# Two token mixers as one stage each, with the next head's projections issued between the steps, and a gated merge in one stage

**Profile.** The page is one execution under the profiler, slowest core; times in us unless marked ns, Lnnn a source line. Parts: engine busy times, 40 slices in busy tenths (PEclk is TensorE's granted clock), DMA queues, the critical chain, the costliest instruction groups (busy, mean ns, idle before and its releaser), DMA issues. The chain is left out here.

```text
span 4793.9 us, 81962 instructions
## 1 busy us (share of the span) xinstructions
PE 3995.2 (83%) x34256; PEld 2657.1 (55%) x34256; DVE 1694.9 (35%) x4052; ACT 1046.1 (22%) x2328; POOL 142.2 (3%) x110
## 2 busy tenths in 40 slices
PE   5766768999879986999967767789998799779998
PEld 3554445777768843444345544457777688434443
DVE  1444444555532223111114354445555322231111
ACT  2222232333331110000022122223333221100000
POOL 0000000000000000111100000000000000001111
PEclk8888778999989997999978877799999899879999
DMA  5210000000012126999852000000000111369998
GB/s 209 105 40 30 15 31 31 18 5 16 3 46 79 56 88 265 399 397 393 331 207 93 21 30 31 16 32 17 5 16 3 66 70 45 136 265 396 396 395 307
DMA packets 78388, 611.75 MB, mean 128 GB/s; under 512 B 12756, under 2 KB 30164, under 8 KB 41444
## 3 DMA queue, kind: packets, MB, share of 16 engines
q1 hardware_dynamic: 65764, 583.88, 30.7%
q0 software_dynamic: 12288, 23.07, 2.2%
HBM read 581.19 MB, written 30.97 MB: 128 GB/s over the span
## 5 line engine op out<-in xcount | busy, mean ns | idle before, releaser
L2257 PE MATMUL ps<-expert_w,expert_xT 128*64 128x512 f32 x2048 | 457.7, 600 | 3.2 <-DVE expert_xT L2346 3.2
L1013 PE MATMUL ps<-merge_h_high,merge_w_high 128*128 128x320 f32 x768 | 264.3, 344 | 57.4 <-DVE merge_w_low L1050 57.4
L2257 PEld LDWEIGHTS ps<-expert_w,expert_xT 128*64 128x64 f32 x2048 | 142.3, 138 | 288.3 <-issue 284.3
L786 PE MATMUL ps<-w_da,hT 128*128 128x384 f32 x640 | 227.4, 520 | 30.7 <-PEq L128 30.7
L289 PE MATMUL ps<-hT,w_ml 128*128 128x320 f32 x768 | 229.5, 462 | 18.6 <-PEq L128 18.6
L1014 PE MATMUL ps<-merge_h_low,merge_w_high 128*128 128x320 f32 x768 | 242.3, 315 | 0.0
L1015 PE MATMUL ps<-merge_h_high,merge_w_low 128*128 128x320 f32 x768 | 241.9, 315 | 0.0
L2262 PE MATMUL ps<-expert_w,expert_xT 128*32 128x256 f32 x4096 | 234.3, 381 | 0.0
L2257 PE MATMUL ps<-expert_w,expert_hT_l 128*64 128x512 f32 x1024 | 226.8, 595 | 0.5 <-ACT expert_hT_l L2331 0.5
L1018 PE MATMUL ps<-yT,merge_w 128*128 128x320 f32 x768 | 222.2, 432 | 0.0
L1334 PE MATMUL ps<-hT,w_rw 128*128 128x320 f32 x640 | 210.6, 456 | 0.9 <-ACT rw_vt L1678 0.3
(11 more groups left out here) (420 smaller groups left out, 6951.0 us busy)
## 6 DMA issues: line engine op xcount, KB each, us to landing
expert_w<-in_w_expert SPq DMA_DIRECT2D x192, 2048.0 KB, 17.5
merge_w<-in_w_merge SPq DMA_DIRECT2D x16, 2304.0 KB, 8.7
w_mod_ring<-in_w_mod SPq DMA_DIRECT2D x32, 1024.0 KB, 6.6
w_mod_first<-in_w_mod SPq DMA_DIRECT2D x8, 2048.0 KB, 14.6
w_ml<-in_w_ml SPq DMA_DIRECT2D x8, 2048.0 KB, 7.5
w_da<-in_w_da SPq DMA_DIRECT2D x8, 1536.0 KB, 6.6
w_rw<-in_w_rw SPq DMA_DIRECT2D x8, 1536.0 KB, 6.9
w_out<-in_w_out SPq DMA_DIRECT2D x8, 1024.0 KB, 9.7
```

What stands on the lines that cost most here:

```text
L786: m = nc.tensor.matmul(g.ps[:, t, 0:3 * P], g.hT[:, k, tile(t)], w[:, k, :], start=k == 0, stop=k == KB - 1)
L1013: nc.tensor.matmul(bank, high[:, k], xh, start=q == 0 and k == 0, stop=False)
L2257: m = mm(g.ps[64 * n:64 * n + 64, bank, :], lhs, w[:, j, kk, 512 * n:512 * n + 512], start=first, stop=last)
```

**Old kernel.**

| | us |
|---|---|
| median of 3 runs | 4823.71 |
| the runs | 4793.15, 4827.94, 4823.71 |
| the profiled execution | 4795.7 |
| its span in the profile | 4793.9 |
| PE busy | 3995.2 (83%) |
| PE weight loads busy | 2657.1 (55%) |
| DVE busy | 1694.9 (35%) |
| ACT busy | 1046.1 (22%) |
| POOL busy | 142.2 (3%) |

**Task.**

```
u = h @ w_in                       # mLSTM, attention, RWKV and gate columns
y_ml = mlstm_branch(...)           # 4 heads of 128, two directions, chunks of 128 tokens
y_da = diff_attn_branch(...)       # 4 heads, two score maps each, values of 128
y_rw = rwkv_branch(...)
gates = sigmoid(u_gate)            # 3 branches x 1024 channels
merged = sum_b gates[b] * (y[b] @ w_branch[b])
x = x + g1 * (merged @ w_out)
```

**Change tried.** It does four things.

1. **mLSTM.** The four heads are one stage without a hardware loop. Head h+1's projections are cut into nine units (six groups of 320 columns, the key transposes, four tiles of values, one tile of values), and PE issues at most two of them per step of head h, in the gaps `beside(h, n, 0)` and `beside(h, n, 1)`; ScalarE takes each from PSUM at the same place in its own order. q, k, o, kv and the state are double. A third weight buffer is added and the weights of head 1 are fetched in `mlstm_gates`. Head h's norm is finished in the steps of head h+1. The square root and reciprocal become a power of -0.5 on GpSimd; `sigmoid` becomes a tanh with a second ScalarE instruction; the per-head copies of the gate scalars and rows are gone.
2. **Attention.** The same: one stage; half a tile's projection (4 matmuls) in each of two gaps of a step, one PSUM bank (7) for all of them; head h+1's norm and rotation on VectorE in head h's steps; norms by a power on GpSimd.
3. **Merge.** The split, the four pairs and the output product are one stage. Weights come in 24 pieces of 512 and 256 KB into six places. The split is made in halves that PE waits for one by one. `w_out` and part of the gate go into the places of merge weights that are no longer needed.
4. SP's order follows.

The core of the diff (the attention and merge parts follow the same pattern as what is shown):

```
@@ mlstm_gates, SP: behind the w_mod loads
+                sp.wait_ge(st.v_ready, 2)
+                sp.dma_start(g.w_ml[:], g.ins["w_ml"][l, 1]).then_inc(g.w_ml_loaded, 16)
@@ mlstm_heads, PE
-        head(0, True, True)
-        with nc.Fori(1, H - 1) as h:
-            head(h, False, True)
-        head(H - 1, False, False)
+                for N in range(H * NS):
+                    h, n = divmod(N, NS)
+                    if N + 1 < H * NS:
+                        scores(N + 1)
+                    beside(h, n, 0)
+                    pe.wait_ge(st.prob_ready, N + 1)
...
+                        m = nc.tensor.transpose(g.ps[:, 2, d * P:(d + 1) * P], prob[:, N % 2, d], g.c["ident"])
+                    m.then_inc(st.probT_ready, 1)
+                    beside(h, n, 1)
...
+                    if N + 1 < H * NS:
+                        updates(N + 1)
+                    beside(h, n, 2)
@@ mlstm_heads, ACT
+                    beside(h, n, 0)
+                    act.wait_ge(st.probT_ready, N + 1)
...
+                    lane(s.copy(probT[:, N % 2].rearrange("p d t -> p (d t)"), g.ps[:, 2, 0:2 * P]), st.probT_taken)
+                    beside(h, n, 1)
@@ mlstm_heads and attention_heads, POOL
+                    p.tensor_scalar(stat[:, 2], stat[:, 1], 1.0 / DH, EPS, ALU.mult, ALU.add).then_inc(st.mean_ready, 1)
+                    pool.wait_ge(st.mean_ready, h + 1)
+                    p.tensor_tensor(stat[:, 3], stat[:, 2], power[:], ALU.pow).then_inc(st.inv_ready, 1)
@@ attention_heads, PE
+                    if t + 1 < NT:
+                        scores(T + 1)
+                    if h + 1 < H:
+                        project(h + 1, t, 0)
+                    if h and t == 0:
+                        turn_back(h - 1)
+                    pe.wait_ge(st.comb_ready, T + 1)
...
+                    i.then_inc(st.probT_ready, 1)
+                    if h + 1 < H:
+                        project(h + 1, t, 1)
+                    pe.wait_ge(st.probT_taken, T + 1)
...
+                    i.then_inc(st.o_ready, 1)
+                    if t == NT - 1 and h + 1 < H:
+                        turn(h + 1)
+                        scores(T + 1)
@@ attention_heads, ACT
+                    lane(s.activation(o[:, t], g.ps[:, 6, 0:P], ACT.Copy, scale=rec[:, T % 2, 0:1]), st.o_taken)
+                    if h + 1 < H:
+                        values(h + 1, t)
@@ attention_heads, DVE
+                    combine(T)
+                    if h and t == 0:
+                        finish(h - 1)
+                    if t + 1 < NT:
+                        maxima(T + 1)
+                    if h + 1 < H:
+                        token_sums(h + 1, t)
+                        if t:
+                            rotated(h + 1, t - 1)
+                        if t == NT - 1:
+                            rotated(h + 1, t)
+                            take_keys(h + 1)
+                            maxima(T + 1)
+                    if t == NT - 1:
+                        value_sums(h)
+                        value_scale(h)
@@ merge, SP
+                for piece in range(PIECES):
+                    u, b = piece // 3 % 2, piece % 3
+                    if piece >= 6:
+                        sp.wait_ge(st.proj_ready, 2 * (piece - 5))
+                    sp.dma_start(w[:, u, 12 + 8 * b:20 + 8 * b], g.ins["w_merge"][l, piece // 3, :, 12 + 8 * b:20 + 8 * b]).then_inc(loaded[piece % 6], 16)
+                    sp.dma_start(w[:, u, 4 * b:4 * b + 4], g.ins["w_merge"][l, piece // 3, :, 4 * b:4 * b + 4]).then_inc(loaded[piece % 6], 16)
...
+                for c in range(2):
+                    sp.wait_ge(st.proj_ready, 42 + 6 * c)
```

More of the change, by code:

```diff
@@ L740, in attention_heads @@
         lam2 = sb("da_lam2", [P, 6])
+        power = sb("da_power", [P, NT])
         with stage(nc, "sums_ready", "exps_ready", "chain") as st, nc.Block() as block:
@@ L777, in _ @@
[L777 to L791 removed]
+                    sp.wait_ge(st.v_ready, NT * h + 1)
@@ L1067, in merge @@
-        wo = sb("w_out", [P, 2, KB, 512])
-        gate = sb("gate1", [P, 2, D])
-        scratch = sb("gated", [P, 512])
-        with stage(nc, "w0_loaded", "w1_loaded", "w2_loaded", "w3_loaded", "gate_loaded", "out_ready", "taken", "chain") as st, nc.Block() as block:
-            loaded = (st.w0_loaded, st.w1_loaded, st.w2_loaded, st.w3_loaded)
-            order = [(c, t) for c in range(2) for t in range(NT)]
+        w = sb("merge_w", [P, 2, 36, P])
+        wh = sb("merge_w_high", [P, 2, KB, P], F32R)
@@ new lines, in _, with highs @@
+            @block.scalar
+            def _(act):
+                lane = Lane(act, st.act_chain)
+                def highs(piece, q):
+                    if q == 0:
+                        act.wait_ge(loaded[piece % 6], 32 * (piece // 6 + 1))
+                        if piece >= 2:
+                            act.wait_ge(st.proj_ready, 2 * piece - 2)
+                            act.wait_ge(st.low_ready, 2 * piece - 2)
+                    high, _, whole = halves(piece)[q]
+                    lane(nc.scalar.copy(high, whole), st.high_ready)
+                for p in range(2):
+                    for k in range(KB):
+                        if p == 0 and k % 4 == 0:
+                            highs(0, k // 4)
+                        lane(nc.scalar.copy(hh[:, k, half(p)], g.hT[:, k, half(p)]), st.hh_ready, wait=k == KB - 1)
+                for n in range(2 * PIECES):
+                    if n % 2 == 0 and n + 2 < 2 * PIECES:
+                        for q in range(2):
+                            highs(n // 2 + 1, q)
+                    act.wait_ge(st.gate_ready, n + 1)
+                    if n >= 2:
+                        act.wait_ge(st.taken, n - 1)
+                    lane(nc.scalar.activation(sg[:, n % 2], g.ps[:, 2 * (n % 4), 0:HALF], ACT.Sigmoid), st.sig_ready)
@@ L1083, in _, with lows @@
             @block.vector
             def _(dve):
-                lane = Lane(dve, st.chain)
-                dve.wait_ge(st.gate_loaded, 16)
+                lane = Lane(dve, st.dve_chain)
+                v = nc.vector
+                def lows(piece, q):
+                    high, rest, whole = halves(piece)[q]
+                    dve.wait_ge(st.high_ready, 2 * piece + q + 1)
+                    lane(v.tensor_tensor(rest, whole, high, ALU.subtract), st.low_ready)
+                for p in range(2):
+                    for k in range(KB):
+                        if p == 0 and k % 4 == 0:
+                            lows(0, k // 4)
+                        dve.wait_ge(st.hh_ready, KB * p + k + 1)
+                        lane(v.tensor_tensor(hl[:, k, half(p)], g.hT[:, k, half(p)], hh[:, k, half(p)], ALU.subtract), st.hl_ready, wait=k == KB - 1)
@@ L1093, in _ @@
[L1093 to L1102 removed]
+                    lane(v.tensor_tensor(scratch, g.ps[:, n % 4, :], gate_of(int(t > 0), c), ALU.mult), st.out_taken)
@@ L1105, in pad_tile @@
+                    lane(v.tensor_tensor(g.x[:, t, cols], g.x[:, t, cols], scratch, ALU.add))
 def pad_tile(t):
```

1094 lines of the change are left out of this document (616 added, 478 removed).

**After the run.** Run time went down by 5.7%.

The changed kernel takes **4535.4 us** (median of 4 runs, 4532.5 to 4544.5) against 4810.5 for the kernel before, measured beside it (4793.2 to 4827.9). The ratio is 0.943, 95% interval 0.939 to 0.948. The forecast was 4560, the range 4490 to 4650. The profiled execution has a span of 4531.9 us, 262.0 less than the 4793.9 before.

What follows compares the result with a forecast made beforehand. mLSTM and attention alternate between PE alone and a chain round PE, ACT and DVE; PE bounds the merge. Gains 46 + 43 + 34 = 123 per layer, 246 for two: 4795.7 - 246 = 4550, plus 10: 4560 us, range 4490 to 4650.

Steps and rivals of the forecast that it cites:

- five steps of five small groups: mLSTM, PE's work in an interleaved head: small groups at 0.61 us each at most, 15 us of the 54.3 taken.
- the norms of heads 0 to 2: mLSTM: the GpSimd norm of these heads is hidden beside other work and costs nothing.
- The long steps: Attention: a step is a ring through PE, ACT and DVE, 10.7 us between combinations; PE's 9.2 is not the bound.
- The end: Attention, from a head's last combination to the next head's first: no cover, 11.7 plus 8.6, so 20.3 us.
- A head's first step: Attention: the step with the short context tile, from a head's first combination to its second, 7.8 us.
- the slow clock behind the end: Attention: PE nearly idle at a head's end falls to 1.2 GHz, delaying its next transposes by 5 us.
- the rival of the low clock: Attention: the clock stays low and PE bounds a step, 7.7 us more each, 185 in all: 4735 us; chance 0.06.
- the three edges between pairs: Merge: the edges between the four pairs of branch products go, 3 x 7.1 = 21 us per layer.
- The output edge: Merge, at the output product: PE's idle 7.04 us and the slow first result go, 9 us per layer.
- nine uncovered pairs a layer: GpSimd scale and power, 1.2 us a pair, met uncovered at eight places in attention and one in mLSTM.
- the rival of the slow power: GpSimd's power is slow: 4600 us at 4.5 a pair, gain gone at 11, 5008 at 15; chance 0.04.
- The units push the steps out: mLSTM and attention: waits at units lose a third of both gains, 60 us: 4620 us; chance 0.12.

Runs made afterwards that it cites:

- filled_end: The changed kernel plus products nobody reads, put where PE stands at the end of an attention head: 4524.2 us, beside 4535.7 for the changed kernel.
- merge_out_late: The changed kernel with both halves of the output weights fetched only after the merge's last group of branch products: 4554.3 us.
- power_twice: The changed kernel with every power on GpSimd made twice, same result: 4557.7 us.
- mlstm_bunched: The changed kernel with all nine units of the next head's projections together in step 3 of a head: 4592.8 us, ratio 0.958.
- end_reordered_again: Repeat: the changed kernel with attention's rotations ahead of the sums and VectorE's and PE's work at a head's end in another order: 4516.3 us.
- filled_reordered: The kernel of `end_reordered_again` plus products nobody reads where PE stands at an attention head's end: 4492.0 us, ratio 0.939.

**Why the prediction was right, and which terms were off.**

The forecast 4560 was 25 us above the result. The mechanism of each part came as foreseen: work set closer, stage by stage, with the gains in the parts that were named. Of the 25 us, 10 are the amount added for the median, the rest is a sum of gains that was 16 us too small; mLSTM alone was 18 too small, and what remains partly cancels.

- **mLSTM: forecast 46, measured 55 per layer.** The term was "five steps of five small groups, 0.61 us each at most, 15 us" per head. The groups follow each other every 0.45 us and the transposes take 0.21, so it is 10, not 15. By the prediction's own division, 35.2 us and three interleaved heads, a head is now (188.25 - 35.2) / 3 = 51.0 and not 54.3. That is 3.3 us and not 5 because something else was put too low: the prediction counted the norms of heads 0 to 2 as hidden, and head 2's is not. PE waits 8.5 us for VectorE in front of L647, nearly all in the last head, 4.99 of it behind that norm. This is the largest error: 9 us per layer.
- **Attention: forecast 43, measured 44.** The long steps were forecast at 10.7 and the one with the short rotation at 9.3: they are 10.8 and 10.4, and 10.25. The end was forecast at 20.3: 21.05 end to end. A head's first step was forecast at 7.8, and 5 us stood apart for the slow clock behind the end. In `filled_end`, where the clock holds, that step is 7.5 and 7.7; in the changed kernel it is 10.4 and 9.5, so the slow clock costs less than the 5, 2.2 an end over the stage. But head 0's first step is 12.1 at a clock of 0.77, for which no run shows the remedy. From one head's first combination to the next's were forecast 62.5, 63.8 and 63.8 us; measured are 65.2, 63.7 and 62.2. That these sums agree within 1 us is in part luck: the errors cancel. That PE would have pauses and not be the bound held, and the rival of the low clock fell: in the steps behind a head's first the clock was at 1.00 for most of the time, and the mean of the stage rose to 0.85. The hole on PE at a head's end was forecast at 10 us or more; its waits there add up to 9.0.
- **Merge: forecast 34, measured 33.** Groups of 5.67 us without gaps between blocks (24 pieces at 11.33 us each): the three edges between pairs gave 19.9 us, forecast 21. The output edge gave 8.8, forecast 9: 7.04 of idle time plus most of the slow first result, 8.8 us before and 7.2 now; `merge_out_late` gives back 7.9 of it. The start gave 4.1, forecast 4: the first product of branches comes 11.9 us behind the stage's start instead of 15.9.
- **GpSimd.** The pair is 1.4 to 1.5 us by rows, 1.2 forecast; nine uncovered pairs a layer were forecast, 8.5 were found by `power_twice`. The count is right, its make-up is not: forecast were eight in attention and one in mLSTM, found are 6.5 and 2.1 a layer. With c at 1.5 the rival of the slow power stayed at a seventh of its break-even. The Trainium skill's "GPSIMD Engine Reference", section "Performance versus the Vector engine", has elementwise work there about twice as slow as on VectorE. Here the scale of 128x5 takes 0.20 to 0.21 us on GpSimd (L558, L948) and an operation of the same kind and width on VectorE (L799) 0.17, so for this narrow shape the trace shows less than that ratio. The scale of 128x4 (L941) takes 0.32 in the mean. The power takes 1153 ns, for which VectorE has no row here.
- **Table loads.** In the mLSTM and attention stages of layer 0 before there were 25 loads of 1.28 us; in those of the changed kernel there is none. The Trainium skill's "ScalarE: Activation LUTs", section "Table sets: the hidden batching unit", puts tanh in the set of exp; the trace agrees.
- **The units push the steps out.** `mlstm_bunched` is the measure: taking them out from between the steps costs 29 us a layer, so they are beside the steps and not in front of them. The waits that they do cause on PE in layer 0's mLSTM are 6.8 us in front of the units.
- **The 10 us** added for the median weren't needed: the profiled execution and the median differ by 1.3 us (4534.1 is the time of the profiled one).
- **Sums.** At 4.5 us a pair the nine places cost 29.7 us a layer, not 25, which makes 4609 and not 4600; the break-even is near 10.6 and not 11. Without any stall mLSTM would gain 53, not 54, and the part of attention's end behind the rotations adds up to 8.4, not 8.6. None of this moves the forecast by more than 2 us.

**What to carry to other kernels.**

When a chain of small operations and a block of dense work alternate, issue the block in units into the chain's gaps; here that gave half of the mLSTM's gain, and it kept the matrix engine's clock up besides. The loop's last round has nothing beside it: look there for work that was hidden in the others. Then look in each engine's queue for work that is ready but stands behind a wait: moving it ahead took 0.9 to 1.5 us off each step, and the gain has to be looked up at the end of the loop too, where half of it came back. Take the cost of a small group from the distance between two starts, not from the duration of a row.

**What was not expected.**

The granted clock moves the time of stages that nobody touched. The changed kernel ran in the profiles once with a span of 4531.9 and once with 4549.6 us, and in layer 0's RWKV the second lost 18 of 665 us. Three of its stretches of 60 us, one in each of three heads:

```profile
843.90:903.90 60.00, 56.40 (x788) 45.69 (x785) 26.39 (x62) 20.99 (x51) 0.00 (x0) 0.86 0.08 29
994.00:1054.00 60.00, 56.39 (x757) 44.70 (x756) 25.77 (x60) 18.76 (x45) 0.00 (x0) 0.86 0.08 28
1128.00:1188.00 60.00, 54.30 (x761) 44.29 (x761) 29.73 (x66) 16.37 (x44) 0.00 (x0) 0.86 0.01 2
```

Nearly the same stretches of work in the shorter profile:

```profile
842.90:902.90 60.00, 55.17 (x885) 44.51 (x880) 31.00 (x74) 21.81 (x53) 0.00 (x0) 0.97 0.09 31
981.00:1041.00 60.00, 56.28 (x865) 44.62 (x862) 30.20 (x70) 21.49 (x53) 0.00 (x0) 1.00 0.08 28
1126.00:1186.00 60.00, 52.13 (x880) 43.59 (x879) 31.20 (x73) 22.98 (x56) 0.00 (x0) 0.97 0.01 2
```

PE is as busy in both, but does fewer instructions at 0.86 than at 0.97 to 1.00. The same step shows in other kernels: in the profiles of `end_reordered_again` and `filled_reordered` layer 1's RWKV takes 681 us and layer 0's 663, at mean clocks of 0.93 and 0.96 in the first of them. Runs of one kernel often lie such a step apart: those of `end_reordered_again` at 4499 to 4501 and at 4516 to 4517. That the step in the runs without a profile is RWKV's too is not shown. What decides in one execution stays open; a difference of under 20 us between two of these kernels has to be read from the stage that was changed, as was done here with attention's length, and not from the median alone.
